# The high and low halves of g: split in scan order inside the last gate group, put into token order by the sigmoids

**Profile.** How to read it: one execution, slowest core, us unless ns; L and a number is a source line. 1 busy time by engine, 2 the same in 40 slices (tenths; PEclk the granted TensorE clock), 3 DMA queues, 4 the chain that set the end, 5 groups by cost and what they waited for, 6 DMA issues and landing times.

```text
span 1565.1 us, 21895 instructions
## 1 busy us (share of the span) xinstructions
PE 1543.8 (99%) x8605; PEld 1335.4 (85%) x8605; DVE 658.1 (42%) x1032; ACT 421.7 (27%) x576; POOL 480.1 (31%) x117
## 2 busy tenths in 40 slices
PE   7999999999999999999999999998999999999999
PEld 6999888999999878878787787878988888888887
DVE  7697771248884142333424334248603224500000
ACT  7312332421111313323233332315411111311110
POOL 4333232323332323222322223222333323333331
PEclk9999999999999999999999999998999999999999
DMA  7524449634224354464544555446234424332440
GB/s 272 138 83 156 140 144 177 223 133 135 85 99 143 100 133 119 126 150 127 149 115 109 146 141 123 127 155 223 80 126 144 141 89 148 114 132 73 144 148 34
DMA packets 166635, 209.26 MB, mean 134 GB/s; under 512 B 106640, under 2 KB 124848, under 8 KB 152880
## 3 DMA queue, kind: packets, MB, share of 16 engines
q1 hardware_dynamic: 63840, 133.85, 28.3%
q10 hardware_dynamic: 102736, 74.57, 16.0%
HBM read 162.99 MB, written 42.76 MB: 131 GB/s over the span
## 4 chain that ended last, share of the span: by engine, by line
PE 96%; DVE 1%; ACT 1%; issue 1%; DMA 0%; SPq 0%; ACTq 0%
PE ps L774 34%; PE ps L471 24%; PE ps L869 14%; PE ps L564 9%; PE ps L777 8%; PE ps L709 1%; PE ps L686 1%; PE ps L687 1%; PE ps L695 1%; DVE ssum L1383 1%; PE ps L671 1%; PE ps L545 1%; PE ps L735 0%; PE ps L702 0%; PE ps L703 0%
## 5 line engine op out<-in xcount | busy, mean ns | idle before, releaser
L438 POOL TENSOR_TENSOR w_lo<-raw,w_hi 128x2048 fp32r<-128x2048 f32 (+1 forms) x111 | 479.5, 4321 | 1060.1 <-ACT w_hi L902 1060.1
L902 ACT ACTIVATE w_hi<-raw 128x2048 fp32r<-128x2048 f32 (+1 forms) x111 | 196.8, 1776 | 711.2 <-PE ps L777 291.7
L774 PE MATMUL ps<-x_hi,w_hi 128*128 128x512 f32 x512 | 205.2, 401 | 0.0
L774 PE MATMUL ps<-x_hi,w_lo 128*128 128x512 f32 x512 | 199.8, 390 | 0.0
L774 PE MATMUL ps<-x_lo,w_hi 128*128 128x512 f32 x512 | 199.5, 390 | 0.0
L471 PE MATMUL ps<-x_hi,w_hi 128*128 128x320 f32 x768 | 176.7, 311 | 11.1 <-DVE x_lo L1376 11.1
L471 PE MATMUL ps<-x_lo,w_hi 128*128 128x320 f32 x768 | 175.6, 310 | 0.0
L471 PE MATMUL ps<-x_hi,w_lo 128*128 128x320 f32 x768 | 175.4, 310 | 0.0
L471 PEld LDWEIGHTS ps<-x_hi,w_hi 128*128 128x128 f32 x768 | 128.5, 189 | 12.9 <-issue 9.9
L471 PEld LDWEIGHTS ps<-x_hi,w_lo 128*128 128x128 f32 x768 | 129.0, 188 | 0.0
L471 PEld LDWEIGHTS ps<-x_lo,w_hi 128*128 128x128 f32 x768 | 128.8, 188 | 0.0
(11 more groups left out here) (254 smaller groups left out, 2469.3 us busy)
## 6 DMA issues: line engine op xcount, KB each, us to landing
raw<-in_wts SPq DMA_DIRECT2D x99, 1024.0 KB, 4.9
g_scr<-gbuf ACTq DMA_DIRECT2D x8, 1024.0 KB, 8.0
gate_in<-g_scr ACTq DMA_DIRECT2D x8, 1024.0 KB, 6.0
x_raw<-in_xT SPq DMA_DIRECT2D x16, 320.0 KB, 7.8
z_scr<-E ACTq DMA_DIRECT2D x16, 320.0 KB, 2.2
Y<-in_x_tok ACTq DMA_DIRECT2D x20, 256.0 KB, 4.6
out_y_tok<-Y ACTq DMA_DIRECT2D x20, 256.0 KB, 2.7
c_scr<-powers SPq DMA_DIRECT2D x16, 256.0 KB, 4.3
```

The lines of the kernel that those rows point to most:

```text
L438: return nc.gpsimd.tensor_tensor(w_lo[p][:, cols], raw[p][:, cols], w_hi[p][:, cols].bitcast(F32), ALU.subtract)
L774: last = nc.tensor.matmul(ps[:, bank, :], w[p][:, col + P * i:col + P * i + P], act[:, 0:PROMPT], start=opens, stop=final and w is w_lo)
L902: return nc.scalar.activation(out, in_, func, **kw)
```

**Timings so far.**

| what | value |
|---|---|
| profiled execution, device time | 1566.93 us |
| its span in the trace | 1565.1 us |
| granted clock, mean over the span | 0.996 |
| TensorE matmul (PE) busy | 1543.8 us, 99% |
| VectorE (DVE) busy | 658.1 us, 42% |
| ScalarE (ACT) busy | 421.7 us, 27% |
| GpSimd (POOL) busy | 480.1 us, 31% |
| last gate group's fourth unit: ScalarE copies its high half | at 1038.71, after 7.06 us idle for TensorE |
| the same: GpSimd makes its low half | 1040.70 to 1045.28 |
| GLU's second unit: high half on ScalarE | 1059.89, 1.92 us |
| GLU's second unit: low half on GpSimd | 1061.89, 4.55 us |
| sigmoids of the last gate group's 4 prompt tiles | 1069.76, 2.20 us |

**Computes.**

```
h = rmsnorm(x) @ w_in                    # u, z_a, q, k, v, z_b, g_a, g_b
g    = gelu(S5(u))                       # state-space scan, 640 tokens x 1024
br_a = g * sigmoid(g @ w_glu + b_glu) * silu(z_a)
br_b = attention(q, k, v) * silu(z_b)
y    = x + (sigmoid(g_a) * (br_a @ w_out_a) + sigmoid(g_b) * (br_b @ w_out_b)) @ w_o
```

**Modification.** The eight high halves of g are written inside the last gate group, ahead of the copy of that group's fourth unit of weights, as soon as x's high tiles 0 to 7 have been read; four low halves are written there too, as soon as tiles 8 to 11 have been read, and the other four after the group's eviction. Halves of g keep scan order, so both the copy and the subtraction read and write in one plain run. The product then leaves its columns in scan order, and the sigmoid that evicts them writes with a stride of 8 elements to get token order. The high half of GLU's second weight unit moves from between the copies of g to behind the gate sigmoids.

```diff
@@ scalar: g_body @@
                 load_v(c, 1)
                 store_o(c, 0)
+                if last:
+                    act.wait_ge(gel_loaded, 16 * HT)
+                    act.wait_ge(proj_done, U_GLU - 2)
+                    for t in range(HT):
+                        A(g_hi[:, t, :], G_t[t], ACT.Copy).then_inc(g_hi_done, 1)
                 hi_g(c, 4)
                 exps(c, 2, 2, SKEYS)
@@ scalar: behind the groups @@
             g_body(7, False, True)
-            act.wait_ge(gel_loaded, 16 * HT)
             act.wait_ge(proj_done, U_GLU)
             load(za_in[:], z_scr[0:8].rearrange("t p n -> p t n"), za_loaded)
-            for t in range(HT):
-                A(g_hi[:, t, :].rearrange("p (k s) -> p s k", s=STEP),
-                  G_t[t].rearrange("p (s k) -> p s k", s=STEP), ACT.Copy).then_inc(g_hi_done, 1)
-                if t == 2:
-                    hi(U_GLU + 1, 1, U_GLU // 2)
-                if t == 4:
-                    group_samples(7, gbuf[1])
+            group_samples(7, gbuf[1])
             store_o(7, 2)
             group_gates(7, gbuf[1])
+            hi(U_GLU + 1, 1, U_GLU // 2)
@@ scalar: sigmoid of the GLU units @@
-                    A(halves(Eb[m % 2][:]), acc4(n % 2, m % 2), ACT.Sigmoid,
+                    A(Eb[m % 2][:].rearrange("p (k h s) -> p h s k", h=2, s=STEP // 2),
+                      acc4(n % 2, m % 2).rearrange("p h (s k) -> p h s k", s=STEP // 2), ACT.Sigmoid,
                       bias=bcol[:, m:m + 1]).then_inc(acc_free if m % 2 else glu_sig, 1)
@@ vector: g_lo_tile @@
-                v.tensor_tensor(g_lo[:, t, :].rearrange("p (k s) -> p s k", s=STEP),
-                                G_t[t].rearrange("p (s k) -> p s k", s=STEP),
-                                g_hi[:, t, :].bitcast(F32).rearrange("p (k s) -> p s k", s=STEP),
-                                ALU.subtract).then_inc(g_split, 1)
+                v.tensor_tensor(g_lo[:, t, :], G_t[t], g_hi[:, t, :].bitcast(F32), ALU.subtract).then_inc(g_split, 1)
@@ vector: g_body @@
                 gate_o(c, 1, 256)
+                if last:
+                    dve.wait_ge(proj_done, U_GLU - 1)
+                    for t in range(4):
+                        g_lo_tile(t)
                 copy_pt(c, 2, PTsm, PTst, (5, 6), ST, 256)
                 if last:
                     dve.wait_ge(h_staged, 64 * 8)
                 g_evac(c, gbuf[1 if last else 0])
                 if last:
-                    for t in range(4):
+                    dve.wait_ge(proj_done, U_GLU)
+                    for t in range(4, HT):
                         g_lo_tile(t)
                 gate_o(c, 2, P)
-                if last:
-                    for t in range(4, HT):
-                        g_lo_tile(t)
```

**Predicted.** The prediction took TensorE as the bound nearly everywhere. From 1566.88 us it subtracted 10.7 for the split's waits and slow clock and added 0.65 for the last strided sigmoid: 1556.8 us, range 1554.5 to 1560.5.

**Effect.** The edit saved 0.61% of the run time.

| | before | after |
|---|---|---|
| median | 1566.82 us (4 runs, 1566.64 to 1567.06) | 1557.52 us (4 runs, 1557.21 to 1557.92) |
| ratio | | 0.9939, 95% interval 0.9926 to 0.9952 |
| span of the profiled execution | 1565.1 us | 1555.5 us |
| last gate matmul to first out product | 68.25 us | 57.79 us |
| first out product to the end of the span | 441.36 us | 442.08 us |

The kernel is 9.3 us faster. The last two rows are cut by two marks on TensorE: the start of the last gate matmul (1055.49 before, 1055.63 after) and the start of the first matmul on branch B's halves (1123.74 and 1113.42). The GLU stretch lost 10.46 us, the stretch behind it gained 0.72 us, and the part before differs by 0.14 us: 10.46 - 0.72 - 0.14 = 9.6 us, the difference of the spans.

The account below looks back on a forecast made before the run.

Parts of the forecast that it names:

- the cost of the split: Start of the GLU product: splitting g costs TensorE 10.7 us, 6.4 of waiting and about 4.3 of slow clock.
- the slow clock to be a consequence of the gaps: Start of the GLU product: after each gap TensorE runs at half the granted clock for a while, about 4.3 us in all.
- the strided sigmoid: GLU evictions: the sigmoid takes 1.42 us against 0.77; only the last is on the path, adding 0.65 us.
- the high halves to take 6.2 us: Last gate group: eight plain copies at about 0.77 us each take 6.2 us and fit into ScalarE's 7 us of idleness.
- GLU's second weights about 2 us early: Second GLU weight unit: copied some 2 to 4 us later, yet ready about 2 us before its product begins.
- The way to a slower kernel: Last group: four low halves each stretched to 4.43 us by GpSimd's subtraction cost up to 12.4 us; slower kernel's chance 0.02.
- the change takes the split off the path: Start of the GLU product: making halves of g earlier, in the last group and ahead of TensorE, removes the 10.7 us.

**Why the prediction was right.**

The main cause of the 9.3 us: TensorE no longer waits for the low halves of g (what is left of g after rounding) at the start of the GLU product. Before, it waited 6.4 us in two gaps there, and ran at half the granted clock (0.50, the 1.2 GHz level) behind each; now it has no wait in that stretch and the clock stays at 1.00. From the last gate matmul to the first out product the time fell from 68.25 to 57.79 us: 6.4 us of waiting and, as the rest, about 4.1 us of slow clock. The pairs of matmuls bear the rest out: behind the first gap nine took 4.2 us, behind the second ten took 5.3 us, where the undisturbed rate makes it 2.6 and 2.9 us.

- The prediction put the cost of the split at 10.7 us, from the end of the last attention matmul to the end of the first GLU unit, less an undisturbed unit. The measured fall is 10.46 us, so the term was right. It comes out 0.2 us large because the unit that was subtracted, 14.1 us, ran between other marks: between the marks of the sum an undisturbed first unit takes 14.4 us (1056.99 to 1071.36 in the changed kernel with plain sigmoids), and 24.83 - 14.37 is 10.46 us.
- It took the slow clock to be a consequence of the gaps. That was shown: with one gap of 2.2 us put into the changed kernel, the same stretch grew by 3.75 us, at a granted clock that fell to 0.50 after the gap. That the DMA engines were full at the time is no cause: after the change they are as full (1.07 of their time) at a clock of 1.00.
- It priced the strided sigmoid at 0.65 us on the path, once. The wait is there (0.65 us), and with the sigmoids plain the part behind fell from 442.08 to 441.46 us.
- It expected the high halves to take 6.2 us in ScalarE's idle 7 us; they took 5.13. There was some luck in this: only about 4.8 of the 7.06 us were left when the copies could begin, so that 6.2 us would not have fitted; the 5.13 us put off the weight copy behind them by 0.25 us, which delayed no matmul. (The table ahead of the prediction, and the text on the change, call the weight unit that ScalarE copies next the gate group's fourth; it is GLU's first, which does not alter the sum.) It expected GLU's second weights about 2 us early: they were ready at 1069.2, and TensorE needed them at about 1071.1 (1057.00 and a unit of 14.1).
- The way to a slower kernel, four low halves each held by GpSimd, did not come: the four took 3.02 us together, 2.4 us behind the end of GpSimd's subtraction.
- The predicted time, 1556.8 us, is 0.7 us below the measured 1557.5, within the range.

Where the reasoning was thin is what it gave the credit to. It said that the change takes the split off the path, as if the place alone did this; the plain passes stood in it only as the price of a copy. The runs say that the place needs them. With the early place and the old strided passes the kernel took 1568.3 us in the median (ratio 0.9991, interval 0.9976 to 1.0006), no gain: eight copies took 9.98 us and put GLU's first weights off by 4.7 us, and VectorE's softmax, which GpSimd's subtraction of those weights holds in either kernel, was set free that much later; the second weights came so late that their subtraction met VectorE's products of z_a and g. Six executions of ten were about 7 us slower than the other four, and in the one of these slower ones that was traced TensorE waited 6.3 us for that subtraction. With those products held back the early place was worth 6 us (1561.36 us), in all five executions. The plain passes alone, at the old place, were worth 2.3 us (1565.19 us). Together the two took 10.46 us off the stretch, where alone they took 6.3 (with the collision removed) and 1.7. The place is not a single thing either: the change also moves the copy of GLU's second weights from among the copies of g to behind them. At the old place the subtraction of those weights held the fourth low half (4.43 us for one tile), and the longer of the two waits, 4.1 us, stood there. What that move alone would give is not shown.

The Trainium skill, page "SBUF — State Buffer", section "Who interferes with whom", says that a VectorE instruction with two inputs in SBUF contends with a GpSimd instruction that reads SBUF, and that the order of issue decides which of the two is blocked. The traces agree on the first point: a low half of 0.8 to 1.4 us took 4.4 to 4.6 us beside GpSimd's subtraction. On the second they agree for these low halves, which began 0.6 and 1.3 us behind the subtraction. For a subtraction that began amid VectorE's run of products they do not settle it: in one execution it took 4.91 us, in another of the same kernel about 10.4 us.

**What to carry to other kernels.**

When the engine that sets the end waits for a short chain of preparation, look for the moment at which the chain's inputs and the memory that it overwrites are free, not for the place where its result is used; and price the gap with the slow clock behind it (here 6.4 us of waiting cost 10.5). Before moving work into another engine's idle time, compare its length with what is left of that idle time once the work can begin: of 7.1 us 4.8 were left, 5 us of copies put the next copy off by 0.25 us, 10 us of copies by 5.0 us, and that delay ran through two other engines. A pass that only reorders data can be left to an instruction that is not waited for; here seven of eight strided sigmoids cost nothing.

**What was not expected of the hardware.**

- A GpSimd subtraction that starts while VectorE runs instructions back to back can be held not for one of them but for the rest of the run: with the early place and the strided passes one took about 10.4 us in place of 4.6, when 6 us of VectorE's eight products of z_a and g were still to come. Which engine wins changes from execution to execution of one kernel: in another, GpSimd took 4.91 us, and VectorE's eight products, which met two subtractions, 19.56 us in place of about 11.
- The changed kernel itself is close to this: the subtraction of GLU's third weight unit took 10.89 us and ended at 1084.4, and TensorE needed it at about 1085.2 (1057.00 and two units of 14.1).
- Not every gap of this size brought the slow clock. Behind waits of 2.2 and 2.3 us the clock fell; behind one of 1.21 us the nine pairs that followed ran at the full rate. With the early place and the strided passes TensorE waits 1.5 us for the attention's tile: behind this wait the clock fell in two traces (to means of 0.62 and 0.73 over four microseconds), and in a third, of the kernel with the z_a products held back, it stayed at 1.00, there also behind a wait of 1.8 us. What decides this was not tried.
